# Stick-breaking attention: every softplus kept as a rounded high and low part, and all running sums as rounded products

### Which function is being tuned?

```python
z = jnp.einsum('bhqd,bhkd->bhqk', qb, kb) * scale
past = s_idx < t_idx
log_beta = jax.nn.log_sigmoid(z)
log_1m_beta = jnp.where(past, jax.nn.log_sigmoid(-z), 0.0)
between = lax.cumsum(log_1m_beta, axis=3, reverse=True) - log_1m_beta
weights = jnp.where(past, jnp.exp(log_beta + between), 0.0)
outs.append(jnp.einsum('bhqk,bhkd->bhqd', weights.astype(vb.dtype), vb))
```

### What was edited?

The 768 off columns of the softplus get a rounded high part (VectorE) and low part (GpSimd) as the own columns had. All sums become rounded products of high and low parts; VectorE's three `drop_sums` and their semaphore go, and their sums are products with `neg_ones` of each block. Both parts have two buffers; those of one set and all off parts lie in the second half of the weight ring (`whi`, `wlo`), so the split of the next stage's weights into that half moves behind the last head's weights. The mix is called between the off sums of the high part and those of the low part. The scores' blocks and row halves stay as they were (their operands get names).

```diff
-        sp_hi = at("soft_hi", [P, SEQ], hid_at + 42 * KB, F32R)
-        sp_lo = at("soft_lo", [P, SEQ], hid_at + 85 * KB, F32R)
+        OFF = STICK - SEQ
+        soft_own = [(at("soft_own_hi0", [P, SEQ], hid_at + 42 * KB, F32R), at("soft_own_lo0", [P, SEQ], hid_at + 85 * KB, F32R)),
+                    (whi[:, 1, OFF:STICK], wlo[:, 1, OFF:STICK])]
+        soft_off = [(whi[:, 1, 0:OFF], wlo[:, 1, 0:OFF]), (whi[:, 1, STICK:TILE], wlo[:, 1, STICK:TILE])]
...
 # GpSimd
-                pool.wait_ge(sp_done, 3 * h + 2)
-                if h >= 1:
-                    pool.wait_ge(cs_done, 2 * (h - 1) + 1)
-                nc.gpsimd.tensor_tensor(sp_lo[:, :], stick[h % 6][:, 0:SEQ], sp_hi[:, :].bitcast(F32),
-                                        ALU.subtract).then_inc(sp_low, 1)
+                for part, (hi, lo) in enumerate((soft_own[h % 2], soft_off[h % 2])):
+                    pool.wait_ge(sp_done, 4 * h + 2 * part + 2)
+                    if h >= 2:
+                        pool.wait_ge(cs_done, 2 * (h - 2) + 2)
+                    nc.gpsimd.tensor_tensor(lo[:, :], stick[h % 6][:, STICK_PARTS[part]], hi[:, :].bitcast(F32),
+                                            ALU.subtract).then_inc(sp_low, 1)
...
 # TensorE
-            def stick_sums(h):
+            def stick_sums(h, between):
...
-                pe.wait_ge(sp_done, 3 * h + 2)
-                own_sums(sp_hi)
-                pe.wait_ge(sp_done, 3 * h + 3)
-                end_sums(sp_hi)
-                nc.tensor.matmul(flat[:, REST[1]:REST[1] + P], neg_ones[:, :].bitcast(F32), sp[:, 2 * P:3 * P],
-                                 start=False, stop=True, skip_group_check=True)
-                pe.wait_ge(sp_low, 2 + h + 1)
-                own_sums(sp_lo)
-                end_sums(sp_lo).then_inc(cs_done, 1)
-                for c0, c1 in ((512, 1024), (1024, STICK)):
-                    nc.tensor.matmul(flat[:, c0:c1], neg_up_to[:, :].bitcast(F32), sp[:, c0:c1], start=False, stop=True,
-                                     skip_group_check=True)
-                pe.wait_ge(sums_done, 3 * h + 3)
-                for to, c0, c1 in ((REST[1] + P, 2 * P, 3 * P), (REST[0] + P, 0, 2 * P)):
-                    mm = nc.tensor.matmul(flat[:, to:to + c1 - c0], neg_ones[:, :].bitcast(F32), drop_sum[:, h % 2, c0:c1], start=False,
-                                          stop=True, skip_group_check=True)
-                mm.then_inc(cs_done, 1)
+                def own_ends(part):
+                    add(one, REST[0], part, P, 3 * P)
+                    add(one, REST[1], part, 2 * P, 2 * P)
+                    add(one, REST[2], part, 3 * P, P)
+
+                def off_sums(part):
+                    add(up, SEQ, part, 0, SEQ)
+                    add(up, 2 * SEQ, part, SEQ, STICK - 2 * SEQ)
+                    add(one, REST[0] + P, part, REST[1] - SEQ, 2 * P)
+                    add(one, REST[0] + 2 * P, part, REST[2] - SEQ, P)
+                    return add(one, REST[1] + P, part, REST[2] - SEQ, P)
+
+                (own_hi, own_lo), (off_hi, off_lo) = soft_own[h % 2], soft_off[h % 2]
+                pe.wait_ge(sp_done, 4 * h + 2)
+                add(up, 0, own_hi, 0, SEQ)
+                pe.wait_ge(sp_low, 2 + 2 * h + 1)
+                add(up, 0, own_lo, 0, SEQ).then_inc(cs_done, 1)
+                pe.wait_ge(sp_done, 4 * h + 3)
+                own_ends(own_hi)
+                own_ends(own_lo)
+                pe.wait_ge(sp_done, 4 * h + 4)
+                off_sums(off_hi)
+                between()
+                pe.wait_ge(sp_low, 2 + 2 * h + 2)
+                off_sums(off_lo).then_inc(cs_done, 1)
...
-                    stick_sums(h)
-                    if h == 2:
-                        pe.wait_ge(evac_done, ST["v"].evac1)
-                    if h >= 2:
-                        stick_mix(h // 2 - 1, h % 2)
+
+                    def mix_before(h=h):
+                        if h == 2:
+                            pe.wait_ge(evac_done, ST["v"].evac1)
+                        if h >= 2:
+                            stick_mix(h // 2 - 1, h % 2)
+
+                    stick_sums(h, mix_before)
...
 # ScalarE
-                    else:
-                        split(st.it0 + st.iters, 1, st.part1)
                     stick_weights(h, 0)
                     if h + 1 < HEADS:
                         stick_ln(h + 1, 1)
                     stick_weights(h, 1)
+                    if h + 1 == HEADS:
+                        split(st.it0 + st.iters, 1, st.part1)
...
 # VectorE, in stick_soft
+                    V.tensor_copy(hi[:, :], sp[:, columns]).then_inc(sp_done, 1)
```

More of the change, by code:

```diff
@@ L309, in build_blocks @@
             (tmp_at, tmp_at + 5 * KB, tmp_at + 10 * KB, hid_at + 32 * KB, hid_at + 37 * KB, hid_at + 76 * KB))]
-        drop_sum = at("drop_sums", [P, 2, 3 * P], hid_at + 81 * KB)
         neg_up_to = at("neg_up_to", [P, P], hid_at + 84 * KB, F32R)
         neg_ones = at("neg_ones", [P, P], hid_at + 84 * KB + 512, F32R)
-        sp_hi = at("soft_hi", [P, SEQ], hid_at + 42 * KB, F32R)
-        sp_lo = at("soft_lo", [P, SEQ], hid_at + 85 * KB, F32R)
+        OFF = STICK - SEQ
+        soft_own = [(at("soft_own_hi0", [P, SEQ], hid_at + 42 * KB, F32R), at("soft_own_lo0", [P, SEQ], hid_at + 85 * KB, F32R)),
+                    (whi[:, 1, OFF:STICK], wlo[:, 1, OFF:STICK])]
+        soft_off = [(whi[:, 1, 0:OFF], wlo[:, 1, 0:OFF]), (whi[:, 1, STICK:TILE], wlo[:, 1, STICK:TILE])]
         after, _ = new("mask_after", [P, P])
@@ L426, in build_blocks @@
             sem(n) for n in "shift_done ln_shifted dev_sq ln_m2 ln_var".split())
-        sp_low, z_done, abs_done, exp_done, ln_part, sp_done, sums_done = (
-            sem(n) for n in "sp_low z_done abs_done exp_done ln_part sp_done sums_done".split())
+        sp_low, z_done, abs_done, exp_done, ln_part, sp_done = (
+            sem(n) for n in "sp_low z_done abs_done exp_done ln_part sp_done".split())
         cs_done, w_done, o_done, o_hi, o_ready = (sem(n) for n in "cs_done w_done o_done o_hi o_ready".split())
@@ L1713, in stick_scores @@
                                  skip_group_check=True)
+                own_keys, own_queries = k_f[:, h // 2, :], q_f[:, h // 2, :]
                 def own_block(j):
                     block = slice(j * P, (j + 1) * P)
-                    return nc.tensor.matmul(flat[:, block], k_f[own, h // 2, block], q_f[own, h // 2, block], start=False,
+                    return nc.tensor.matmul(flat[:, block], own_keys[own, block], own_queries[own, block], start=False,
                                             stop=True, skip_group_check=True)
@@ L1732, in stick_scores @@
                 own_block(3).then_inc(z_done, 1)
-                later_queries(1, own, k_f[:, h // 2, :], q_f[:, h // 2, :]).then_inc(z_done, 1)
-            def stick_sums(h):
+                later_queries(1, own, own_keys, own_queries).then_inc(z_done, 1)
+            def stick_sums(h, between):
                 flat = psum[:, 4 * (h % 2):4 * (h % 2) + 3, :].rearrange("p b n -> p (b n)")
[L1738 to L1745, removed]
-                                            start=False, stop=True, skip_group_check=True)
-                pe.wait_ge(sp_done, 3 * h + 2)
-                own_sums(sp_hi)
-                pe.wait_ge(sp_done, 3 * h + 3)
-                end_sums(sp_hi)
-                nc.tensor.matmul(flat[:, REST[1]:REST[1] + P], neg_ones[:, :].bitcast(F32), sp[:, 2 * P:3 * P],
-                                 start=False, stop=True, skip_group_check=True)
-                pe.wait_ge(sp_low, 2 + h + 1)
-                own_sums(sp_lo)
-                end_sums(sp_lo).then_inc(cs_done, 1)
-                for c0, c1 in ((512, 1024), (1024, STICK)):
-                    nc.tensor.matmul(flat[:, c0:c1], neg_up_to[:, :].bitcast(F32), sp[:, c0:c1], start=False, stop=True,
-                                     skip_group_check=True)
-                pe.wait_ge(sums_done, 3 * h + 3)
-                for to, c0, c1 in ((REST[1] + P, 2 * P, 3 * P), (REST[0] + P, 0, 2 * P)):
-                    mm = nc.tensor.matmul(flat[:, to:to + c1 - c0], neg_ones[:, :].bitcast(F32), drop_sum[:, h % 2, c0:c1], start=False,
-                                          stop=True, skip_group_check=True)
-                mm.then_inc(cs_done, 1)
@@ new lines, in stick_sums, with add @@
+                up, one = neg_up_to[:, :], neg_ones[:, :]
+                def add(matrix, to, part, c0, n):
+                    return nc.tensor.matmul(flat[:, to:to + n], matrix, part[:, c0:c0 + n], start=False, stop=True,
+                                            skip_group_check=True)
+                def own_ends(part):
+                    add(one, REST[0], part, P, 3 * P)
+                    add(one, REST[1], part, 2 * P, 2 * P)
+                    add(one, REST[2], part, 3 * P, P)
@@ L2592, in stick_weights @@
                 act.wait_ge(cs_done, 2 * h + part + 1)
```

(9 more changed lines are left out.)

### What does the profiler show before the change?

How to read it: one execution, slowest core, us unless ns; L and a number is a source line. 1 busy time by engine, 2 the same in 40 slices (tenths; PEclk the granted TensorE clock), 3 DMA queues, 4 the chain that set the end, 5 groups by cost and what they waited for, 6 DMA issues and landing times.

```text
span 2377.4 us, 36786 instructions
## 1 busy us (share of the span) xinstructions
PE 2330.8 (98%) x14851; PEld 2032.8 (86%) x14851; DVE 1644.8 (69%) x2208; ACT 1064.5 (45%) x1394; POOL 339.0 (14%) x294
## 2 busy tenths in 40 slices
PE   7799999999999999999999999999999999999999
PEld 7688899988886678999878779999888878899987
DVE  8835877746667778777586556999636755799942
ACT  6421544532335725446224443455423544455622
POOL 6402100002002340000224241000122002000000
PEclk9899999999999999999999999999999999999999
DMA  2432333233322133332333324233333212333332
GB/s 58 96 105 89 101 108 104 80 106 102 102 101 67 35 97 88 106 105 84 91 114 97 94 62 120 76 107 88 105 103 127 71 54 72 89 107 107 87 106 85
DMA packets 328910, 219.68 MB, mean 92 GB/s; under 512 B 11253, under 2 KB 319115, under 8 KB 328683
## 3 DMA queue, kind: packets, MB, share of 16 engines
q1 hardware_dynamic: 322362, 208.46, 29.8%
q0 software_dynamic: 3024, 7.90, 1.4%
q10 hardware_dynamic: 3360, 1.02, 0.2%
HBM read 206.59 MB, written 2.10 MB: 88 GB/s over the span
## 4 chain that ended last, share of the span: by engine, by line
PE 89%; DVE 5%; POOL 3%; ACT 2%; issue 1%; SPq 0%; DMA 0%; DVEq 0%; ACTq 0%; POOLq 0%
PE psum L1488 9%; PE psum L1490 9%; PE psum L1489 9%; PE psum L1244 9%; PE psum L1245 9%; PE psum L1246 9%; PE psum L1457 3%; PE psum L1458 3%; PE psum L1459 3%; PE psum L1659 1%; PE psum L1661 1%; PE psum L1660 1%; PE psum L1356 1%; PE psum L1352 1%; PE psum L1353 1%
## 5 line engine op out<-in xcount | busy, mean ns | idle before, releaser
L2249 ACT CAST w_hi<-w_stage 128x2048 fp32r<-128x2048 f32 x118 | 225.6, 1912 | 583.5 <-PE psum L1246 389.8
L3219 DVE TENSOR_TENSOR w_lo<-w_stage,w_hi 128x2048 fp32r<-128x2048 f32 x118 | 281.7, 2387 | 238.7 <-ACT w_hi L2249 238.6
L1488 PE MATMUL psum<-x_sum_hi,w_hi 128*128 128x256 f32 x1088 | 308.0, 283 | 0.0
L1490 PE MATMUL psum<-x_sum_hi,w_lo 128*128 128x256 f32 x1088 | 307.9, 283 | 0.0
L1489 PE MATMUL psum<-x_sum_lo,w_hi 128*128 128x256 f32 x1088 | 307.9, 283 | 0.0
L2319 ACT CAST w_hi<-w_parts 128x1024 fp32r<-128x1024 f32 x204 | 213.4, 1049 | 201.1 <-PE psum L1490 111.1
L3347 DVE TENSOR_TENSOR w_lo<-w_parts,w_hi 128x1024 fp32r<-128x1024 f32 x204 | 248.2, 1219 | 51.3 <-ACT w_hi L2319 50.2
L1488 PE MATMUL psum<-x_hi,w_hi 128*128 128x256 f32 x816 | 230.9, 283 | 0.0
L1489 PE MATMUL psum<-x_lo,w_hi 128*128 128x256 f32 x816 | 230.9, 283 | 0.0
L1490 PE MATMUL psum<-x_hi,w_lo 128*128 128x256 f32 x816 | 230.9, 283 | 0.0
L1244 PE MATMUL psum<-hidden_raw_hi,w_hi 128*128 128x512 f32 x572 | 223.6, 391 | 0.3 <-DVE w_lo L3219 0.3
(11 more groups left out here) (653 smaller groups left out, 5395.7 us busy)
## 6 DMA issues: line engine op xcount, KB each, us to landing
w_stage<-in_ffn_w_down_dram SPq DMA_DIRECT2D x64, 704.0 KB, 4.7
w_parts<-in_ffn_w_gu_dram SPq DMA_DIRECT2D x144, 256.0 KB, 3.5
w_parts<-in_ffn_w_gate_dram SPq DMA_DIRECT2D x64, 256.0 KB, 3.0
w_parts<-in_ffn_w_up_dram SPq DMA_DIRECT2D x64, 256.0 KB, 3.2
w_stage<-in_ev_w_in_dram SPq DMA_DIRECT2D x10, 1024.0 KB, 5.2
w_stage<-in_ssm_w_glu_dram SPq DMA_DIRECT2D x8, 1024.0 KB, 5.6
w_stage<-in_ffn_w_gu_dram SPq DMA_DIRECT2D x8, 1024.0 KB, 5.2
w_stage<-in_sb_w_qkv_dram SPq DMA_DIRECT2D x8, 1024.0 KB, 5.2
```

The lines of the kernel that those rows point to most:

```text
L1488: nc.tensor.matmul(dst, hi, x_hi[:, k, :], start=(start and k == 0), stop=False, skip_group_check=True)
L1490: mm = nc.tensor.matmul(dst, lo, x_hi[:, k, :], start=False, stop=(k == DC // 2 - 1), skip_group_check=True)
L2249: nc.scalar.copy(whi[:, half, :], wst[:, half, :]).then_inc(whi_done, 1)
L3219: V.tensor_tensor(wlo[:, half, :], wst[:, half, :], whi[:, half, :].bitcast(F32), ALU.subtract).then_inc(wlo_done, 1)
```

### How long did it take before?

| | before |
|---|---|
| median of 3 runs | 2378.43 us |
| profiled execution | 2379.26 us, span 2377.4 us |
| TensorE busy, whole span | 2330.8 us (98%) |
| VectorE, ScalarE, GpSimd busy | 1644.8, 1064.5, 339.0 us |
| 780 to 830 us: TensorE, VectorE, ScalarE, GpSimd busy | 49.71, 36.78, 35.87, 15.51 us |
| first half of a pair's mix, second half, in the chain of waits | 1.02, 1.45 us |
| granted TensorE clock, 780 to 830 us | 1.00 |

### What was expected?

TensorE was taken to bound the middle of the attention heads; about 0.4 us lost over 12 steady heads gives 5 us, with under 1 us perhaps given back at the last head: 2383.5 us, range 2375 to 2390.

### Faster or slower?

Run time stayed within half a per cent, up by 0.17%.

The changed kernel takes 2382.83 us (median of 19 runs, 2379.34 to 2385.37) against 2378.43 us: 4.4 us slower, ratio 1.0017 with a 95% interval of 1.001 to 1.0023. The span of the profiled execution grew from 2377.4 to 2382.5 us.

A forecast was written before the change was run, and what follows sets the result against it.

The forecast's parts named there:

- TensorE bounds the stretch, and what a head loses reaches the end: Sixteen attention heads, about 725 to 838 us: TensorE bounds the middle, 744.6 to 813 us, and the stages behind.
- A head goes from 6.10 to 6.5 us and from 6.46 to 6.9 us: Steady heads, short and long mix: the mix before the last low sums delays ScalarE's second exponential, costing about 0.4 us.
- The forecast's own terms: Short-mix head: sums 3.0 us, mix 1.02, exponential from 4.0 to 4.8, next scores end 1.6 us later.
- Twelve heads at 0.4 us: Loss of about 0.4 us in each of 12 steady heads, 5 us in all.
- The rounded sums are hardly cheaper than the plain ones: Each head's sums on TensorE: 2.8 us new against 2.9 us old, 3.0 us elapsed in place of 3.05.
- A rounded product of 128 columns: Six in the new sums, unpriced by the profile: 0.06 us by rounded columns, 0.22 at plain rate, taken as 0.14.
- the forecast's sum: New sums of a head: 4 x 0.23 + 2 x 0.17 + 6 x 0.115 + 6 x 0.14 = 2.8 us.
- What VectorE gives up is made up for by a cast of like size: On VectorE, the three drop sums that leave make room for a cast of like size.
- The last head gives back under 1 us: At the last head, shorter plain work may give back under 1 us.
- The strongest way to the other side: 128-column products at rounded rate, sums 2.5 us, exponential hardly delayed, heads 5.9 us, about 2374 us; faster had chance 0.10.
- The chances: Whole kernel's time: faster 0.10, within 0.2% 0.42, slower 0.48.

### Why was the prediction right?

**The main cause: the mix was moved to a place where it no longer covers ScalarE.** Each head ends with sums on TensorE, a second exponential of 0.81 us on ScalarE that needs the last of them, and the scores that reuse the exponential's banks. In the kernel before, the mix (1.02 or 1.45 us) and the mask product behind it ran on TensorE while ScalarE came to that exponential and did it. The change runs the mix first and then the low sums, so TensorE stands still for 0.61 us before the scores in every steady head (heads 2 to 13). In a head with the short mix 0.44 us lay before between the end of the mix and the next scores (775.37 to 775.81); now 0.89 us lie between the end of the low sums and the scores (777.81 to 778.70). The sums themselves got 0.08 us shorter, and 0.45 - 0.08 = 0.37 us is all but 0.01 of what the head lost (6.10 to 6.48). With the mix put back behind the sums, and all else of the change kept, the kernel took 2377.19 us, 5.9 us less than the 2383.13 us of a version timed beside it that kept the changed order (and had GpSimd's low part cut short); with the order alone moved in the kernel before, it took 2388.61 us against 2379.17.

Point by point:

- *TensorE bounds the stretch, and what a head loses reaches the end.* Right, though in the heads with the short mix only just: the exponential ended 0.05 us ahead of the scores there already before. Twelve heads lost 4.84 us, the span grew by 5.1 us and the median by 4.4.
- *A head goes from 6.10 to 6.5 us and from 6.46 to 6.9 us, because the exponential starts at 4.0 us in place of 3.66.* Right: 6.48 and 6.89 us, with starts at 4.09 us and, with the long mix, at 4.50, against 3.73 before counted the same way. The forecast's own terms add up to 6.41 and 6.84 (3.0 + 1.02 or 1.45 + 0.80 + 1.59) and were rounded up; the hand-overs between the engines, 0.06 us, were no term of it. Twelve heads at 0.4 us were put at 5 us.
- *The rounded sums are hardly cheaper than the plain ones: 3.0 us elapsed in place of 3.05.* It came out so, at 2.12 + 0.85 = 2.97 us, but partly by luck, by terms that offset each other. A rounded product of 128 columns was put at 0.14 us and takes, by an estimate, about 0.09: with the mix put back, three products of 256, 128 and 128 columns fill 776.78 to 777.08, 0.30 us, and the wide one is worth 0.115; in the changed kernel two groups of 384, 256 and 128 columns fill 0.35 and 0.40 us (780.79 to 781.14 to 781.54), which leaves 0.06 and 0.12. At 0.09 the forecast's sum would be 2.5 us in place of 2.8, and yet the undivided sums took 2.82: the first product of 512 columns fills 0.34 us (780.22 to 780.56) where 0.23 was counted, and one of 512 with one of 256 behind it 0.40 us (781.54 to 781.94) where 0.345 was. Dividing the sums cost 0.14 us more: from the end of the scores to their own end, without the mix, they took 2.83 us undivided (775.11 to 777.94) and 2.97 divided.
- *What VectorE gives up is made up for by a cast of like size.* About right: three sums that filled 0.69 us (776.08 to 776.77) gave way to one cast of 0.56 us.
- *The last head gives back under 1 us.* It fits: from the sums of head 14 to the next stage's first product it is 8.73 us in place of 9.15 us; that the shorter plain work is the reason was not shown by itself.
- *The strongest way to the other side: 128 columns at the rounded rate, heads of 5.9 us, 2374 us.* The products came nearer to that rate (0.09 us) than to the plain one (0.22), but the sums did not shrink to 2.5 us, and the exponential was delayed all the same, by 0.36 us or more. Even with the order undone, the heads stop at 6.14 to 6.20 us; the chain of waits then runs mostly over VectorE and ScalarE, which no run tested. Twelve heads gained 75.35 - 74.05 = 1.3 us on the kernel before, and the time, 2377.19 us against 2379.17, cannot be told from it (ratio 0.9993, interval 0.9984 to 1.0002).
- *The chances: slower by more than 0.2% 0.48, within 0.2% 0.42.* The ratio 1.0017 lies within 0.2%, in the outcome held a little less likely, and its interval (1.001 to 1.0023) reaches across that border; the point forecast of 2383.5 us missed by 0.7 us.

Not foreseen were the first heads: from the sums of head 0 to those of head 2 the profiled execution after took 15.49 us, before 14.36. The granted clock differed there (below), and the version with GpSimd's low part cut short, with the same order, took 13.96 us, less than before. So this 1.1 us is not counted as a cost of the change, though one execution of each kernel does not settle it.

GpSimd was the strongest rival, since its busy time rose from 14.23 to 24.51 us of 40 and the chain of waits after the change ran along it. Cutting its longest instruction from 1.82 to 0.46 us left the heads at 6.48 and 6.89 us and the time at 2383.13 us.

### What carries over to other kernels?

When one engine's group of instructions releases another engine, put what it can do meanwhile behind that group and not in the middle of it: having the mix ahead of the last sums cost 0.5 us a head in the changed kernel (80.19 against 74.05 us for twelve) and 0.7 us in the kernel before (83.87 against 75.35). Work moved forward can cover one wait and uncover another; here the wait that it could have covered, for the low parts, was not there in the steady heads: with the mix put back, no idle time of TensorE between 780 and 820 us ended with one of them. And where the chain of waits runs along an engine with pieces of "issue" between its instructions, read the timeline's releasers before believing it; shortening that engine's instruction alone settled it here.

### What did the runs show of the hardware?

A rounded product of 128 columns with weights of its own took about 0.09 us (0.06 to 0.12 by the group it stood in), an estimate worked out from the groups above at 0.23 us for 512 columns, against 0.22 us for 128 columns of plain products. The Trainium skill, in "TensorE: Matmul & The Clock Gate", section "Back-to-back issue gap", says that the spacing of such pairs is set by load and product together, and gives 81 ns at 128 columns; the 0.09 us here is near that, and the measurement decides.

TensorE's granted clock fell at the start of this stage, and not by the same amount in each profiled execution: between 738 and 744 us it was 0.72 of full speed in the kernel before, 0.51 in the changed one, 1.00 with the mix put back, 0.77 with the shortened low part and 0.55 with the order alone. These are means over 6 us, as shares of its 2.4 GHz level; about half is its 1.2 GHz level. Just before, from 732 to 738 us, where the fall had begun in three of the five (0.92, 0.95 and 0.88 in the changed kernel, the short low part and the order alone), TensorE had been busy for only 3.9 to 4.2 of 6 us, and as long (4.20 us) in the execution that fell to 0.51 as in the one that stayed at 1.00. The way from the sums of head 0 to those of head 2 was longer where the clock was lower, but not in strict order: 13.20 us at 1.00, 13.96 at 0.77, 14.36 at 0.72, 15.88 at 0.55 and 15.49 at 0.51. The row of the changed kernel:

```profile
738.00:744.00 6.00, 6.00 (x26) 5.06 (x24) 3.34 (x5) 3.39 (x5) 4.12 (x4) 0.51 0.21 46
```

Its columns are the window and its length, then busy time of TensorE, its weight loads, VectorE, ScalarE and GpSimd (instructions in brackets), the granted clock, the share of the DMA engines and GB/s. The changed kernel and the one with the short low part, whose twelve later heads took 80.19 and 80.18 us, differ there by 1.5 us (15.49 and 13.96), which is why the heads were compared from head 2 on.
